# Stick-breaking attention: scans that read their sigmoid from PSUM, and low halves of the merge weights on GpSimd alone

### What is the reference?

```python
def _stick_breaking_weights(scale):
    def fn(scores, q_pos, k_pos):
        z = scores * scale
        strict = k_pos < q_pos
        log_beta = jax.nn.log_sigmoid(z)
        log_keep = jnp.where(strict, jax.nn.log_sigmoid(-z), 0.0)
        after = lax.cumsum(log_keep, axis=log_keep.ndim - 1, reverse=True) - log_keep
        return jnp.where(strict, jnp.exp(log_beta + after), 0.0)
    return fn

proj = x @ w_in                     # q_b, k_b, v_b, the gates and the other branches' inputs
o_b = _sweep_query_blocks(q_sb, k_sb, v_sb, _stick_breaking_weights(1.0 / math.sqrt(64)))   # 8 heads
y_b = (o_b * jax.nn.silu(gate_b)) @ w_branch_sb
g_a, g_b, g_m = jnp.split(jax.nn.sigmoid(x @ w_merge_gate + b_merge_gate), 3, axis=-1)
out = (g_a * y_a + g_b * y_b + g_m * y_m) @ w_out
return _layer_norm(DEEPNORM_ALPHA * x + out, ln_gain, ln_bias)
```

### Which lines change?

The order of the two sigmoids is turned: sigmoid(z) goes to `w` first, and sigmoid(-z) then goes back into the score's own PSUM bank. The scan reads it there and writes `keep`; where its second operand isn't used, it is given `own_key` in place of `keep`. The bank is freed by the scan instead of by ScalarE, and the wait for `keep` to be free moves from ScalarE to VectorE. The small product that carries the fold block's end gets an accumulated output. From unit 23 on (THIRD is 22) GpSimd makes the low halves of the odd units too, 12 more.

```diff
@@ -919,6 +919,7 @@
     k_first_loaded = c.sem("k_first_loaded")
     k_loaded = [c.sem(f"k_loaded{u}") for u in range(2)]
     v_loaded = [c.sem(f"v_loaded{u}") for u in range(2)]
+    parted = c.sem("parted")
     keep_done, scanned, carried, weighted = c.sem("keep_done"), sig.scanned, c.sem("carried"), c.sem("weighted")
     other_done = c.sem("other_done")
     sig_done, gates_done, first_gated = c.sem("sig_done"), sig.gates_done, c.sem("first_gated")
@@ -1077,7 +1078,10 @@
                 pe.wait_ge(fill.read, OWN_EARLY)
                 pe.wait_ge(k_first_loaded, 32)
             else:
-                pe.wait_ge(freed, sc - 2)
+                if sc < BLOCKS * H + 3:
+                    pe.wait_ge(freed, sc - 2)
+                else:
+                    pe.wait_ge(scanned, broken(h, b) - 2)
                 if b == 0:
                     pe.wait_ge(k_loaded[(h - H - 1) % 2], 32 * ((h - H - 1) // 2 + 1))
             for cols, rows, chunk in places(b):
@@ -1193,13 +1197,11 @@
         def sigmoids(h, b):
             sc, u = BLOCKS * h + b, h % 2
             act.wait_ge(scored, sc + 1)
-            if h > H:
-                act.wait_ge(weighted, min(broken(h, b) - 3, broken(h, 0)))
-            at = block_at(b) + (0, 1, 2, 2, 2)[b]
-            act.activation(keep[:, at:at + B], sps[sc % 3][:], ACT.Sigmoid, scale=-scale).then_inc(keep_done, 1)
             act.wait_ge(turned, after("turn", h - 2, b))
             at = block_at(b)
-            act.activation(w[u][:, at:at + B], sps[sc % 3][:], ACT.Sigmoid, scale=scale).then_inc(freed, 1)
+            act.activation(w[u][:, at:at + B], sps[sc % 3][:], ACT.Sigmoid, scale=scale).then_inc(parted, 1)
+            act.wait_ge(parted, broken(h, b) + 1)
+            act.activation(sps[sc % 3][:], sps[sc % 3][:], ACT.Sigmoid, scale=-scale).then_inc(keep_done, 1)
 
         def other(h):
             act.wait_ge(pv_done, GROUPS * (h + 1))
@@ -1359,24 +1361,27 @@
             at = block_at(b) + (0, 1, 2, 2, 2)[b]
             dve.wait_ge(keep_done, sc + 1)
             row = keep[:, at:at + B][:, ::-1]
+            ps = sps[(BLOCKS * h + b) % 3][:, ::-1]
+            if h > H:
+                dve.wait_ge(weighted, min(sc - 3, broken(h, 0)))
             first = 0.0 if b == FOLD else keep[:, at + B:at + B + 1]
             if b in (FRONT, BACK):
                 dve.wait_ge(carried, h - H + 1)
             elif b in (MIDDLE, START):
                 dve.wait_ge(scanned, sc)
             if b in (MIDDLE, START):
-                dve.tensor_tensor_scan(row, row, row, first, ALU.mult, ALU.bypass).then_inc(scanned, 1)
+                dve.tensor_tensor_scan(row, ps, own_key[:, 0:B], first, ALU.mult, ALU.bypass).then_inc(scanned, 1)
             else:
                 if sc == 0:
                     dve.wait_ge(own_key_loaded, 16)
-                dve.tensor_tensor_scan(row, row, own_key[:, b * B:(b + 1) * B][:, ::-1], first, ALU.mult, ALU.add
+                dve.tensor_tensor_scan(row, ps, own_key[:, b * B:(b + 1) * B][:, ::-1], first, ALU.mult, ALU.add
                                        ).then_inc(scanned, 1)
             if b == FOLD:
                 dve.wait_ge(scanned, sc + 1)
                 if h > H:
                     dve.wait_ge(weighted, broken(h - 1, 3))
-                dve.tensor_scalar(keep[:, 2 * B + 1:ROW + 3:3 * B + 1], own_upper_lower, keep[:, 0:1], None, ALU.mult
-                                  ).then_inc(carried, 1)
+                dve.tensor_scalar(keep[:, 2 * B + 1:ROW + 3:3 * B + 1], own_upper_lower, keep[:, 0:1], None, ALU.mult,
+                                  ALU.max, accum_out=own_key[:, 3 * B + 2:3 * B + 3]).then_inc(carried, 1)
 
         def add_halves(h):
             rows = own_rows(h)
@@ -1415,7 +1420,7 @@
                 if j < OWN_EARLY:
                     query_low(j)
                 u = j + fill.w.lead(j)
-                if j < OWN_EARLY or u % 2:
+                if j < OWN_EARLY or u < THIRD and u % 2:
                     fill.low(dve, u)
             s = soft_at(g, SOFT_VALUE)
             if s and s[1] == FOLD:
@@ -1435,17 +1440,13 @@
                 dve.wait_ge(sig.m_high, g - MEM_SPLIT + 1)
                 dve.tensor_tensor(m_lo[:, two], m_raw[:, two], as_f32(m_hi[:, two]), ALU.subtract
                                   ).then_inc(sig.m_low, 1)
-        for j in fill_ends[-1]:
-            u = j + fill.w.lead(j)
-            if u % 2:
-                fill.low(dve, u)
 
     def gpsimd(pool):
         def weigh(h, b):
             sc, u = BLOCKS * h + b, h % 2
             at, k = block_at(b), block_at(b) + (0, 1, 2, 2, 2)[b]
             pool.wait_ge(scanned, broken(h, b) + 1)
-            pool.wait_ge(freed, sc + 1)
+            pool.wait_ge(parted, broken(h, b) + 1)
             if b in (FRONT, BACK):
                 pool.wait_ge(carried, h - H + 1)
             pool.tensor_tensor(w[u][:, at:at + B], w[u][:, at:at + B], keep[:, k + 1:k + B + 1], ALU.mult
@@ -1467,8 +1468,10 @@
                 weigh(*break_at(g, 1))
             for j in fill_ends[g]:
                 u = j + fill.w.lead(j)
-                if j >= OWN_EARLY and u % 2 == 0:
+                if j >= OWN_EARLY and (u % 2 == 0 or u > THIRD):
                     if j == OWN_EARLY:
+                        fill.w.wait_split(pool, u - 2)
+                    if u == THIRD + 1:
                         fill.w.wait_split(pool, u - 2)
                     fill.low(pool, u)
                     split = min(u + 1, fill.w.units)
@@ -1487,9 +1490,7 @@
                 output(h)
                 pool.wait_ge(gated, h - H + 1)
         for j in fill_ends[-1]:
-            u = j + fill.w.lead(j)
-            if u % 2 == 0:
-                fill.low(pool, u)
+            fill.low(pool, j + fill.w.lead(j))
 
     sig.items = len(items)
     return sync, gpsimd, tensor, scalar, vector
@@ -1664,7 +1665,7 @@
             pe.matmul(bank, g_hi[:, k, rows], w_lo[:, cols], start=False, stop=False)
             return pe.matmul(bank, g_lo[:, k, rows], w_hi[:, cols], start=False, stop=(k == KT - 1))
 
-        pe.wait_ge(sig.freed, BLOCKS * HEADS)
+        pe.wait_ge(sig.scanned, BLOCKS * H)
         pe.wait_ge(fill.read, OWN + MERGE)
         pe.wait_ge(sig.bank_free, sig.items)
         pe.wait_ge(sig.summed, HEADS)
```

### Where does the old version spend its time?

One profiled execution on the slowest core, in us unless ns is written; L12 is line 12 of the kernel. 1 busy time (PEld: TensorE's weight loads), 2 busy tenths in 40 slices (PEclk: granted clock), 3 DMA queues, 4 the chain that ended last, 5 costly groups with the idle time before them and its releaser, 6 DMA issues. The chain is left out here.

```text
span 665.1 us, 10547 instructions; the slowest of 8 cores (656.3 to 665.1 us)
## 1 busy us (share of the span) xinstructions
PE 623.6 (94%) x4164; PEld 579.4 (87%) x4164; DVE 408.6 (61%) x691; ACT 325.4 (49%) x585; POOL 136.8 (21%) x98
## 2 busy tenths in 40 slices
PE   7999999999999999899999998889899899988993
PEld 6899899899899898799999998878888799988982
DVE  3643043044054577766666559889988987568764
ACT  4542032033043676655544568457667667454341
POOL 0000000000000000001010014597787863011300
PEclk9999999999999999999999999789999999989997
DMA  8696085883462533821111065387767526763321
GB/s 226 228 249 168 27 191 146 261 190 96 127 159 64 176 96 96 207 64 33 33 33 33 1 190 158 96 255 221 222 162 225 184 66 209 234 221 111 125 82 64
DMA packets 40384, 95.19 MB, mean 143 GB/s; under 512 B 2896, under 2 KB 19664, under 8 KB 37776
## 3 DMA queue, kind: packets, MB, share of 16 engines
q1 hardware_dynamic: 40336, 94.53, 48.8%
HBM read 76.69 MB, written 17.83 MB: 142 GB/s over the span
## 5 line engine op out<-in xcount | busy, mean ns | idle before, releaser
L725 POOL TENSOR_TENSOR ring_w_lo<-ring_w_raw,ring_w_hi 128x1024 fp32r<-128x1024 f32 x12 | 30.6, 2547 | 394.3 <-ACT ring_w_hi L719 394.3
L752 PE MATMUL job<-xo_hi,ring_w_hi 128*128 128x256 f32 x288 | 85.4, 297 | 0.0
L753 PE MATMUL job<-xo_lo,ring_w_hi 128*128 128x256 f32 x288 | 82.3, 286 | 0.0
L754 PE MATMUL job<-xo_hi,ring_w_lo 128*128 128x256 f32 x288 | 82.3, 286 | 0.0
L1451 POOL TENSOR_TENSOR w<-w,sb_keep 128x512 f32<-128x512 f32 x40 | 53.4, 1340 | 37.5 <-DVE sb_keep L1372 26.3
L1178 ACT ACTIVATE block_T<-turn 128x512 fp32r<-128x512 f32 x48 | 28.8, 600 | 63.2 <-PE turn L1098 62.5
L1098 PE MATMUL turn<-ident,w 128*128 128x128 f32 x320 | 49.9, 279 | 9.5 <-POOL w L1451 5.3
L752 PEld LDWEIGHTS job<-xo_hi,ring_w_hi 128*128 128x128 f32 x288 | 56.3, 195 | 1.5
L725 DVE TENSOR_TENSOR ring_w_lo<-ring_w_raw,ring_w_hi 128x1024 fp32r<-128x1024 f32 x38 | 48.7, 1287 | 13.8 <-ACT ring_w_hi L719 13.6
L753 PEld LDWEIGHTS job<-xo_lo,ring_w_hi 128*128 128x128 f32 x288 | 56.2, 195 | 0.8
L754 PEld LDWEIGHTS job<-xo_hi,ring_w_lo 128*128 128x128 f32 x288 | 55.9, 194 | 0.0
(11 more groups left out here) (368 smaller groups left out, 1880.6 us busy)
## 6 DMA issues: line engine op xcount, KB each, us to landing
ring_w_raw<-in_w_gate SPq DMA_DIRECT2D x24, 512.0 KB, 4.8
ring_w_raw<-in_w_last SPq DMA_DIRECT2D x21, 512.0 KB, 4.3
ring_w_raw<-in_w_own SPq DMA_DIRECT2D x20, 512.0 KB, 3.6
vb<-v_stage SPq DMA_DIRECT2D x16, 512.0 KB, 4.1
sb_v<-vb SPq DMA_DIRECT2D x8, 1024.0 KB, 10.3
sb_k<-kb SPq DMA_DIRECT2D x14, 512.0 KB, 7.4
x_raw<-in_xT SPq DMA_DIRECT2D x12, 512.0 KB, 5.5
kb<-kv_w_raw SPq DMA_DIRECT2D x8, 512.0 KB, 6.2
```

The costliest lines, as they stand in the source:

```text
L725: dve.tensor_tensor(lo, self.raw[u % self.RAW], as_f32(hi), ALU.subtract).then_inc(self.low_done[u % 2], 1)
L752: pe.matmul(bank, wh, xh, start=(k == 0), stop=False)
L753: pe.matmul(bank, wh, xl, start=False, stop=False)
L754: mm = pe.matmul(bank, wl, xh, start=False, stop=(k == KT - 1))
```

### How long did it take before?

| | before |
|---|---|
| time, median of 3 (lowest to highest) | 669.28 us (668.37 to 724.53) |
| the profiled execution: time, span of its slowest core | 666.9 us, 665.1 us |
| spans of the 8 cores | 656.3 to 665.1 us |
| busy: PE, DVE, ACT, POOL | 623.6, 408.6, 325.4, 136.8 us |
| granted clock of TensorE, by core | 0.978 to 0.988 of full speed |

### Did it help?

Change in run time: -2.9%.

The changed kernel takes 649.45 us, the median of 5 runs (647.86 to 716.91), against 670.03 us for the kernel before in the same rounds (668.37 to 724.53): a ratio of 0.971, with a 95% interval of 0.969 to 0.973. In some executions of every kernel a group of cores had a mean granted clock of only 0.81 to 0.97 and took longer; the ratio, and the spans of cores compared further down, are of executions and cores without that. The profiled execution took 648.96 us, its slowest core 647.1 us, and the 8 spans went from 656.3 to 665.1 us down to 642.2 to 647.1 us. The time came out of the stick-breaking stage: GpSimd's products of `w`, one for each block, start between 400.9 and 543.8 us before and between 403.3 and 526.7 us after, a stretch 19.5 us shorter (slowest core of each kernel).

What follows compares the result with a forecast made beforehand. VectorE was taken as the limit, then GpSimd at some 123 us, not packable without gaps: the stage's 140 us become about 131, and 9 us off 669.3 gives 660 us, range 650 to 672.

Steps and rivals of the forecast that it cites:

- VectorE sets the pace: Between 410 and 550 us VectorE is the limit, working 127.5 of 140 us against GpSimd's 104.1.
- The mis-sized term: Scans with one operand in PSUM take 0.2 to 0.4 us less each, 7 to 15 us in all.
- The relief of VectorE by 17 us: 12 low halves of merge weights at 1.38 us leave VectorE, about 17 us.
- the forecast of 95 to 103 us: VectorE's work between 410 and 550 us falls to about this and stops being the limit.
- GpSimd becomes the new limit: 12 added low halves, about 32 us, take GpSimd from 104.1 to about 136 us, or some 123 us with shorter operations.
- shorter by about a tenth: GpSimd's operations shorten by this, to some 123 us in all, since VectorE would reach for SBUF less.
- TensorE's 12.1 us of gaps cap the gain: TensorE's idle time between 410 and 550 us limits the gain in any case to 12.1 us.
- the longer hold on the score's PSUM bank: Costs nothing, since TensorE's transpose ahead of that score already waits for the same scan.
- the scan's sigmoid comes later, behind some slack: The sigmoid that the scan needs comes 0.6 us later in its slot, behind some slots of slack.
- The opposite case of the forecast: GpSimd's operations don't shorten, its in-order queue holds products behind low halves; the stage grows some 8 us, to 677 us.

### Why was the prediction right in its direction and short by half?

The cause of the outcome: before the change, a VectorE operation with two operands in SBUF and a GpSimd operation ran one after the other, and the changed scans have only one. With the scans' change and the small product's new form alone, and the low halves left on VectorE, the cores' spans fell by 18.1 us (662.3 to 644.2 us), which is all of the gain; the low halves' move alone made them 9.4 us longer. The Trainium skill says this on its page "SBUF — State Buffer", section "Who interferes with whom": a VectorE instruction with two SBUF inputs contends with a GpSimd instruction that reads SBUF, and one with at most one SBUF input, outside the modes that use both ports, does not. The runs agree: giving 16 scans a PSUM operand that they don't even use took them from a mean of 2.00 us to 1.27 us, while the longest of the other 24 in that kernel still took 3.27 us.

Point by point:

- Forecast 660 us in a range of 650 to 672, with a chance of 0.63 for a change within 2% and 0.29 for more than 2% faster; measured 649.45 us, 2.9% faster and just under the range. The direction held; the gain was forecast as 9 us and was about 20.
- "VectorE sets the pace" held only by its busy time, 127.5 of 140 us. The mutual lock was inside that figure: 37 scans took 71.7 us and at 1.28 us would take 47, so about 24 us of VectorE's busy time were waiting (an estimate from these rows).
- The mis-sized term was the scans: 0.2 to 0.4 us less each was forecast, and 0.61 to 0.72 us was measured (1.89 and 2.00 us became 1.28 us), some 24 us in place of 7 to 15 us. The subtraction that reads PSUM takes 0.66 to 0.69 us in all 80 of its executions in the kernel before, beside GpSimd or not, and had shown the whole effect; the estimate took half of it or less.
- The relief of VectorE by 17 us, from 12 low halves (the subtractions that make a weight's low half) moved to GpSimd, was the wrong step. It was worth nothing together with the scans (644.3 us with it, 644.2 us without), and alone it was the cause of a loss. VectorE's and GpSimd's loads were added up as if separate; while the scans locked GpSimd out, a low half of 2.4 us there for one of 1.2 us on VectorE made the common part longer. VectorE's load did come out inside the forecast of 95 to 103 us, at 99.3, but partly by luck: the scans gave more than was forecast, and the same 140 us now hold more of the work.
- "GpSimd becomes the new limit" did not come true. It works 118.5 of 140 us, with its operations shorter by about a tenth as forecast, or by more (the product went from 1.36 to 1.23 us, a low half from 2.63 to 2.43, a head's 64x256 sum from 1.49 to 0.77), and TensorE waits 0.4 us for its product. The stage is now TensorE's: 137.5 of 140 us busy.
- "TensorE's 12.1 us of gaps cap the gain" failed. The stage became 19.5 us shorter. A busy TensorE wasn't doing all the work it could: 925 matmuls in 127.9 us before, 1067 in 137.5 us after, 138 and 129 ns each. Part of that is the granted clock, 0.95 over this stretch before and 1.00 after on the slowest cores: the means of 0.83, 0.91 and 0.91 in three of its 20 us pieces, which mix the levels of 2.4 and 1.2 GHz, are gone; in the 10 us ahead of the stretch TensorE was busy 8.2 us before and 9.2 us after. Over the whole span the mean clock of the 8 cores rose from 0.983 to 0.989, which is worth about 4 us, an estimate worked out as the difference of (1 - clock) times the span. That gain goes with the end of the lock: over the cores counted in the comparison of spans the clock was 0.991 with the scans and the small product changed alone, and 0.982 with the low halves moved alone. The Trainium skill, "Perfetto Trace Analysis", section "Identifying the Most-Contended Engine", warns that the busy share of matmuls is no good measure of how near TensorE is to its limit, and names the share of its peak work and the busy share of the weight loads instead. This trace agrees: the weight loads took 119.2 of the 140 us before, which leaves 20.8 us and not 12.1, and 131.7 after.
- That the longer hold on the score's PSUM bank would cost nothing was right: between 400 and 550 us the changed kernel's trace has no wait of TensorE for a scan. That the scan's sigmoid comes later, behind some slack, was right as well: VectorE now waits 32.9 us in all for it there, against 6.4 us, and TensorE still waits only 0.4 us for the product behind it. The small product's new form saves about 0.6 us of VectorE each of 8 times (0.88 us against 0.22 and 0.08 for the accumulator's read) and nothing that these spans can tell (645.1 us without it).
- The opposite case of the forecast, a stage 8 us longer with the products held back on GpSimd, is near what the low halves do by themselves: the cores' spans grow by 9.4 us.

What is left open: the turned order of the sigmoids and the moved waits were never run without the PSUM operand, and the scans ran without the low halves' move and without the small product's new form but not without both, so a share of theirs in the 18.1 us isn't excluded; the one unused operand alone gave 9.3 us. And that the low halves on GpSimd are worth nothing beside the new scans rests on two kernels that ran on different chips, on which the kernel before differs by 0.3 us.

### What carries over to other kernels?

Ahead of any count of loads on VectorE and GpSimd, look at the spread of one operation's duration: a scan that takes 1.2 us at best and 3.4 us at worst is waiting inside its own bar, and its busy time is not all work. Give such an operation a PSUM operand, and don't let an unused operand point to SBUF. Move work from VectorE to GpSimd only after the operations with two SBUF operands are out of the way; before that the move cost 9.4 us here, and after it neither cost nor gained.

### What did the hardware show that I had not expected?

- An operand that `bypass` doesn't use counts fully: with it in SBUF the scans had a mean of 2.00 us, with it in PSUM 1.27 us.
- A scan held up by GpSimd ends 1.06 to 1.10 us after GpSimd's operation, 29 times of 40 on the slowest core before, and an undisturbed one takes 1.21 to 1.28 us: all but its first 0.1 to 0.2 us comes after GpSimd is done.
- A product of two columns takes 0.23 to 2.17 us in its plain form, over the kernels here, and 0.22 us in all 8 executions with an accumulated output, plus 0.08 us to read the accumulator. The Trainium skill, "SBUF — State Buffer", section "Who interferes with whom", says that `tensor_scalar` can use both ports, and so contend, but not in the form that also writes its accumulator; these durations agree.
